# Re-ordering the first stage of a hybrid decoder layer: two channel blocks ahead, two GLU buffers, and taps placed by a modelled time

**Profiler page.** One profiled execution on the slowest core, in us unless ns is written; L12 is line 12 of the kernel. 1 busy time (PEld: TensorE's weight loads), 2 busy tenths in 40 slices (PEclk: granted clock), 3 DMA queues, 4 the chain that ended last, 5 costly groups with the idle time before them and its releaser, 6 DMA issues. The chain is left out here.

```text
span 1675.4 us, 28571 instructions; the slowest of 8 cores (1649.7 to 1675.4 us)
## 1 busy us (share of the span) xinstructions
PE 1151.6 (69%) x8002; PEld 646.9 (39%) x8126; DVE 959.5 (57%) x1957; ACT 757.9 (45%) x1547; POOL 296.4 (18%) x382
## 2 busy tenths in 40 slices
PE   2472928667663588778778667777778777756995
PEld 0231503233331345445445344444444444532442
DVE  0139591256675366567567566676676666553554
ACT  0022220233226376567477466565576566431332
POOL 2001111100000132121121031131131132310333
PEclk9786959878876699899889989988989889556998
DMA  9940515924420401121021121111111202903343
GB/s 148 147 62 14 59 24 103 124 52 77 60 51 0 89 15 29 28 65 29 16 65 29 26 55 29 41 40 29 49 42 32 66 2 41 202 14 128 128 150 124
DMA packets 56682, 104.24 MB, mean 62 GB/s; under 512 B 29720, under 2 KB 39384, under 8 KB 51928
## 3 DMA queue, kind: packets, MB, share of 16 engines
q0 software_dynamic: 23872, 58.86, 22.3%
q1 hardware_dynamic: 32664, 43.56, 9.1%
HBM read 139.97 MB, written 21.28 MB: 96 GB/s over the span
## 5 line engine op out<-in xcount | busy, mean ns | idle before, releaser
L400 PE MATMUL ps<-xT,wsl 128*128 128x512 bf16 (+2 forms) x2898 | 629.5, 364 | 103.7 <-DMA xT<-xt 38.5
L400 PEld LDWEIGHTS ps<-xT,wsl 128*128 128x128 bf16 x3008 | 269.0, 105 | 322.9 <-issue 166.1
L535 DVE SCALAR_TENSOR_TENSOR acc<-pre,pv_sb,acc 128x512 f32<-128x512 f32 x240 | 191.4, 797 | 26.9 <-POOL pre L576 10.7
L1557 ACT CAST Qb<-ps 128x512 bf16<-128x512 f32 x192 | 112.0, 583 | 119.6 <-PE ps L1411 118.3
L1083 DVE SCALAR_TENSOR_TENSOR mixT<-ubuf,pvh,mixT 128x1024 f32<-128x1024 f32 x120 | 153.7, 1281 | 0.2
L1751 PE MATMUL ps<-xT,mixT 128*128 128x512 bf16 x564 | 125.7, 383 | 4.3 <-PEq L1202 3.7
L1584 ACT ACTIVATE ubf<-ps,btk 128x128 bf16<-128x128 f32 x136 | 49.9, 367 | 161.8 <-PE ps L1499 161.4
L1634 DVE TENSOR_TENSOR Yb<-ps,Yb 128x512 bf16<-128x512 f32 x128 | 87.9, 687 | 60.0 <-PE ps L1429 54.4
L1670 DVE SCALAR_TENSOR_TENSOR Sb<-Sf,glb,ps 128x128 bf16<-128x128 f32 x120 | 41.2, 343 | 103.7 <-PE ps L1513 81.5
L386 POOL DMA_DIRECT2D wsl<-w x61 | 35.0, 574 | 341.9 <-PE ps L400 263.6
L1553 ACT CAST Pb<-ps 128x512 bf16<-128x512 f32 x160 | 94.9, 593 | 0.2 <-PE ps L1418 0.2
(11 more groups left out here) (280 smaller groups left out, 2025.8 us busy)
## 6 DMA issues: line engine op xcount, KB each, us to landing
wsl<-w POOLq DMA_DIRECT2D x61, 512.0 KB, 7.1
xr<-xown SPq DMA_DIRECT2D x9, 1024.0 KB, 8.5
y<-yo SPq DMA_DIRECT2D x9, 1024.0 KB, 5.2
Ss<-sdelta SPq DMA_DIRECT2D x8, 1024.0 KB, 5.0
odelta_s<-Ss SPq DMA_DIRECT2D x8, 1024.0 KB, 4.5
xT<-w_out POOLq DMA_DIRECT2D x16, 512.0 KB, 14.4
xT<-xt POOLq DMA_DIRECT2D x3, 2048.0 KB, 59.8
kvc<-ck POOLq DMA_DIRECT2D x8, 512.0 KB, 7.3
```

The costliest lines, as they stand in the source:

```text
L400: m = e.matmul(out=ps[bank][:, 0:n], lhsT=wt[:, k, :], rhs=xT[:, k, c0:c0 + n], start=k == 0, stop=k == 15)
L535: e.scalar_tensor_tensor(out=acc[n % 2][:], in0=pre[n % 2][:, t_:t_ + 512], scalar=qw, in1=acc[n % 2][:], op0=ALU.mult, op1=ALU.add).then_inc(
L1557: e.copy(out=Qb[k % 2][:], in_=v3(ps[1][:, 0:512])).then_inc(s_aa.sem, s_aa.up("Q", G, k))
```

**Starting point.**

| | before |
|---|---|
| median of 3 runs | 1677.61 us |
| profiled execution | 1677.16 us |
| span of its slowest core | 1675.4 us |
| spans of the cores | 1649.7 to 1675.4 us |
| TensorE busy | 1151.6 us (69%) |
| VectorE busy | 959.5 us (57%) |
| ScalarE busy | 757.9 us (45%) |
| GpSimd busy | 296.4 us (18%) |
| last tap of the first stage starts at | 495.6 us |

**Task.**

```python
proj = x @ w_in            # glu_a, glu_b, conv_gate, qkv, dn_gate, beta, decay, mem_q, mem_gate
u  = glu_a * sigmoid(glu_b)
hc = causal_dwconv(u, conv_prev, conv_w)       # width 31, 512 channels
out_conv = silu(layer_norm(hc + conv_b)) * silu(conv_gate)
q, k, v = silu(causal_dwconv(qkv, qkv_prev, qkv_conv_w))   # width 4, 8 heads of 128
o, s_final = gated_delta_rule(l2(q), l2(k), v, g, beta, s0)
out_dn  = rms_norm(o) * silu(dn_gate)
out_mem = softmax(mem_q @ mem_k.T) @ mem_v * silu(mem_gate)    # 4 heads of 128
y = layer_norm(alpha * x + concat(out_conv, out_dn, out_mem) @ w_out)
```

**Change tried.** The order of R1 is made anew: GLU of blocks 0 and 1 first, into two buffers (the second lies in rows of `mixT` that the gates of blocks 2 and 3 fill later), then the memory projections with three gates, then the small decay part, block 2, the keys of head 0, block 3, and the attention of heads 0 to 2 with values and queries beside it. `weave` places the taps among these rounds by running totals of modelled engine times; the sample columns of a tap are a round of their own ("tps"). The gates of blocks 2 and 3, which wait for the last tap, move to the tail beside the LayerNorm. The "us" round moves from GpSimd to VectorE, the transposes of the decays become a round "gT", and the rounds share 6 banks of PSUM in place of 8, the other two being for "mkv" and "small". The last two parts of x and the memory tokens are issued at other points.

```diff
+def weave(main):
+    out, have, tap, tps, us = [], -1, 0, 0, 0
+    pe, dve, dma = 22.0, 40.0, 45.0
+    def one():
+        nonlocal tap, tps, us, dve
+        c, j = divmod(tap, 31)
+        if us == c and j >= 8:
+            out.append(("us", c))
+            us += 1
+        out.append(("tap", c, j))
+        dve += 1.35
+        tap += 1
+        while tps < 31 * c + 31 * (j - 7) // 23:
+            out.append(("tps",) + divmod(tps, 31))
+            tps += 1
+            dve += 0.25
+    for r in main:
+        if r[0] == "gl" and r[2] == 0 and r[1] >= 2:
+            while tap < 31 * (r[1] - 1):
+                one()
...
+        if r[0] == "pt":
+            pe = max(pe, dve)
+        pe += pe_us(r)
+        while tap < 31 * (have + 1) and dve + 1.35 < pe:
+            one()
+        out.append(r)
+        if dve_us(r):
+            dve = max(dve, pe) + dve_us(r)
+        if r[0] == "gl" and r[2] == 2:
+            have = r[1]
+        if r[0] == "sc" and tap < 31 * (have + 1):
+            one()
...
-    fill = [
-        [("bt", j) for j in range(5)] + [("small",)] + stream(k_chunks(0)) + [("rki", 0)],
-        stream(v_chunks(0) + q_chunks(0)) + [("mkv", j) for j in range(4)],
-        [("mkv", j) for j in range(4, 8)] + [("mkT",)] + mem_proj(0) + att(0) + att(1),
-        att(2),
-    ]
-    out = []
-    for c in range(4):
-        out += gl(c) + (spread(fill[c], taps(c)) if len(fill[c]) > 31 else spread(taps(c), fill[c]))
-    return out + spread(ln(0) + ln(1) + ln(2), att(3))
+    cg1, k0 = tile("cg", 1), stream(k_chunks(0))
+    main = gl(0) + gl(1) + mkv(0) + tile("cg", 0) + mkv(1) + tile("mg", 0) + mkv(2) + tile("mg", 1) + mkv(3) + cg1[:1] + mkv(4) + cg1[1:]
+    main += mkv(5) + [("mkT",)] + tile("mq", 0)[:1] + mkv(6) + tile("mq", 0)[1:] + mkv(7) + [("bt", j) for j in range(5)] + [("small",)]
+    main += gl(2) + k0[:12] + [("gT",)] + k0[12:] + [("rki", 0)] + gl(3)
+    main += att(0, stream(v_chunks(0))) + att(1, tile("mg", 2) + tile("mg", 3)) + att(2, stream(q_chunks(0)))
+    return weave(main) + spread(tile("cg", 2) + tile("cg", 3) + ln(0) + ln(1) + ln(2), att(3, []))
...
-BK1 = banks(R1, 0, 8)
+BK1 = banks(R1, 0, 6)
+BK1.update({("mkv", _a, _m): 6 + _m for _a in range(2) for _m in range(2)})
+BK1.update({("small", _m): 6 + _m for _m in range(2)})
...
+            ubufs = [ubuf[:], mixT[:, 2:4, :].rearrange("p a n -> p (a n)").bitcast(F32)[:, 0:1054]]
...
-                for i in (2, 3, 4, 5):
+                for i in (2, 3):
                     x_issue(e, i)
+                e.dma_start(out=mT, in_=memt_d[:, :, :]).then_inc(s_mt.sem, s_mt.up(n=16))
...
+                        if c in (2, 3):
+                            e.wait_ge(s_cd.sem, s_cd.at("tap", 3, 30))
...
-                        if c and j == 0:
-                            e.wait_ge(s_cg.sem, s_cg.at("cst", c - 1))
-                            e.wait_ge(s_cd.sem, s_cd.at("tap", c - 1, 30))
+                        u = ubufs[c % 2]
+                        if c >= 2 and j == 0:
+                            e.wait_ge(s_cd.sem, s_cd.at("cst", c - 2))
+                            e.wait_ge(s_cd.sem, s_cd.at("tap", c - 2, 30))
```

More of the change, by code:

```diff
@@ L96, in spread, with pe_us, dve_us @@
         done = upto
+    return out + extra[done:]
+def pe_us(r):
+    return {"gl": (8.4, 8.4, 2.8)[r[2]] if r[0] == "gl" else 0, "cg": 3.2, "mg": 3.2, "mq": 3.2, "bt": 3.8, "small": 3.0, "mkv": 2.0, "mkT": 0.8,
+            "x": 1.05, "sc": 0.7, "pt": 0.6, "pv": 0.6}.get(r[0], 0.0)
+def dve_us(r):
+    return {"gl": 0.7, "small": 9.0, "tp": 0.85, "sc": 0.9, "pt": 0.9, "pv": 0.4, "ss": 0.3}.get(r[0], 0.0)
+def weave(main):
[18 more added lines that the diff above has]
+                one()
+        if r[0] == "gl" and r[2] == 0 and r[1] or r[0] == "mkv" or r[0] in ("cg", "mg", "mq") and r[2] == 0:
+            dma += 4.2 * (2 if r[0] == "gl" else 1) + (17.0 if r in (("cg", 0, 0), ("mg", 0, 0)) else 0)
+            pe = max(pe, dma)
+        if r[0] == "pt":
[10 more added lines that the diff above has]
+            one()
+    while tap < 124:
+        one()
     return out
@@ L101, in gl, with tile, mkv, att @@
     def gl(c):
[L102 to L110, removed]
+        return [("gl", c, j) for j in range(3)]
+    def tile(nm, i):
+        return [(nm, i, j) for j in range(3)]
+    def mkv(*js):
+        return [("mkv", j) for j in js]
+    def att(h, beside):
         a = []
@@ L114, in att @@
             a += ([("sc", h, s)] if s < 5 else []) + ([("pt", h, s - 1)] if 1 <= s < 6 else []) + ([("pv", h, s - 2)] if s >= 2 else [])
[L115 to L118, removed]
+        return spread(beside, a[:12]) + (spread(tile("mq", h + 1), a[12:]) if h < 3 else a[12:])
     def ln(t):
         return [("lns", t), ("lnv", t), ("lnx", t, 0), ("lnx", t, 1), ("lnm", t, 0), ("lnx", t, 2), ("lnm", t, 1), ("lnx", t, 3), ("lnm", t, 2), ("lnm", t, 3)]
-    fill = [
-        [("bt", j) for j in range(5)] + [("small",)] + stream(k_chunks(0)) + [("rki", 0)],
-        stream(v_chunks(0) + q_chunks(0)) + [("mkv", j) for j in range(4)],
-        [("mkv", j) for j in range(4, 8)] + [("mkT",)] + mem_proj(0) + att(0) + att(1),
-        att(2),
-    ]
-    out = []
-    for c in range(4):
-        out += gl(c) + (spread(fill[c], taps(c)) if len(fill[c]) > 31 else spread(taps(c), fill[c]))
-    return out + spread(ln(0) + ln(1) + ln(2), att(3))
+    cg1, k0 = tile("cg", 1), stream(k_chunks(0))
[4 more added lines that the diff above has]
+    return weave(main) + spread(tile("cg", 2) + tile("cg", 3) + ln(0) + ln(1) + ln(2), att(3, []))
 def b_hops(h, g):
@@ L233, in banks @@
             k += 1
[L234 to L237, removed]
         elif r[0] == "lns":
@@ L240, in banks @@
             out["ln2", r[1]] = first + (k + 1) % n
[L241 to L244, removed]
             k += 2
@@ L651, in program @@
             s_kvc = [sig("kvc_dma%d" % i) for i in range(2)]
-            s_kvo = sig("okv_dma")
+            s_kvo = [sig("okv_dma%d" % i) for i in range(2)]
             s_cp, s_ca, s_cd, s_cg = sig("conv_pe"), sig("conv_act"), sig("conv_dve"), sig("conv_pool")
@@ L685, in _ @@
                     head_sync(e, r)
-                    if r[0] == "us":
+                    if r == ("gl", 0, 0):
+                        e.dma_start(out=usamp[:, :, 0:30], in_=sconv[0]).then_inc(s_us.sem, s_us.up(0, n=16))
+                    elif r[0] == "us":
                         c = r[1]
-                        if c == 0:
-                            e.dma_start(out=usamp[:, :, 0:30], in_=sconv[0]).then_inc(s_us.sem, s_us.up(0, n=16))
-                        e.wait_ge(s_cg.sem, s_cg.at("cst", c))
+                        e.wait_ge(s_cd.sem, s_cd.at("cst", c))
                         e.dma_start(out=oconv_p[c], in_=cst[:]).then_inc(s_co.sem, s_co.up("p", c, n=16))
                         e.dma_start(out=oconv_s[c], in_=usamp[:, :, 8:38]).then_inc(s_co.sem, s_co.up("s", c, n=16))
-                    elif r[0] == "tap" and r[2] == 30 and r[1] < 3:
+                    elif r[0] == "tps" and r[2] == 30 and r[1] < 3:
                         c = r[1] + 1
@@ L697, in _ @@
                         e.dma_start(out=usamp[:, :, 0:30], in_=sconv[c]).then_inc(s_us.sem, s_us.up(c, n=16))
-                    elif r == ("mkv", 0):
+                    elif r[0] == "gT":
                         e.wait_ge(s_sa.sem, s_sa.at("gS6"))
@@ L705, in _ @@
                             e.wait_ge(s_ma.sem, s_ma.at("kvst", a, mc))
-                            e.dma_start(out=(omk, omv)[a][128 * mc:128 * mc + 128, :], in_=pf[mc][:]).then_inc(s_kvo.sem, s_kvo.up(a, mc, n=16))
+                            e.dma_start(out=(omk, omv)[a][128 * mc:128 * mc + 128, :], in_=pf[mc][:]).then_inc(s_kvo[mc].sem, s_kvo[mc].up(a, n=16))
                 e.wait_ge(s_co.sem, s_co.at("s", 3))
-                e.wait_ge(s_kvo.sem, s_kvo.at(1, 1))
+                for mc in range(2):
+                    e.wait_ge(s_kvo[mc].sem, s_kvo[mc].at(1))
                 e.wait_ge(s_gcd.sem, s_gcd.at("s"))
@@ L718, in _ @@
                 w_issue(e, 2)
-                for i in (2, 3, 4, 5):
+                for i in (2, 3):
                     x_issue(e, i)
+                e.dma_start(out=mT, in_=memt_d[:, :, :]).then_inc(s_mt.sem, s_mt.up(n=16))
                 e.memset(mqm[:], 0.0).then_inc(s_mg.sem, s_mg.up("zero"))
-                nxt = NW
+                nxt, ended = NW, set()
                 for r in R1:
                     head_pool(e, r)
[L725 to L735, removed]
+                    if r in (("gl", 1, 2), ("cg", 0, 2)):
+                        x_issue(e, 4 + int(r[0] == "cg"))
+                    elif r[0] == "gT":
+                        kvc_issue(e, 0, 0)
+                        e.wait_ge(s_gcd.sem, s_gcd.at("s"))
+                        kvc_issue(e, 0, 1)
                     elif r[0] == "mkv" and r[1] % 4 == 3:
@@ L740, in _ @@
```

(50 more changed lines are left out.)

**Forecast.** The prediction took TensorE and VectorE taking turns to bound the first stage until its tail, because of one GLU buffer. Its terms, -105 us (middle) + 7 (tail) = -98 on 1677.6, gave 1580 us, range 1540 to 1630.

**Outcome.** The edit saved 2.8% of the run time.

The change makes the kernel faster, by about half of what was forecast: the ratio to the time before is 0.9717, 95% interval 0.9693 to 0.974. That is 47 us of 1677.6, or about 1631 us; the forecast was 1580 us with a range from 1540 to 1630, so the time lies just above it. The median over all six runs, 1648.28 us, is raised by runs in which the cores of one die were slowed; the comparisons leave those out, and the undisturbed ones took 1630.74 to 1631.94 us.

The account below looks back on a forecast made before the run.

Parts of the forecast that it names:

- The keys no longer wait behind a whole channel: First stage, middle: most of TensorE's 64.4 us wait for squares should go.
- With two buffers the 95.4 us should mostly go: First stage: VectorE's 95.4 us wait for the gate of the next channel's GLU should mostly go.
- the stretch of 427 us that was to shrink: First stage before the tail, 70 to 497 us: forecast to take 322 us in place of 427.
- TensorE's 83.0 us for softmax results: First stage: TensorE's wait for softmax results that sit behind taps, counted in the stretch from 70 to 497 us.
- The cause is one buffer: First stage: a channel's GLU can't be written until the taps of the one before it are done.
- The floor of the middle is now VectorE's own work: First stage, middle: VectorE's work bounds it at about 247 us, with TensorE close behind.
- 75 us allowed for all waiting: First stage, middle: allowance for transfers at the start and softmax chains, giving 322 us in place of 427.
- less idling would raise its granted clock: First stage, middle: less idling should give TensorE a better clock than 0.78.
- Weight tiles now follow each other faster: First stage, start: it still waits for transfers, their share 1.08 in the first 70 us; part of the 75 us.
- The softmax chains stay: First stage, middle: waiting on softmax chains remains, as part of the 75 us allowed.
- The tail: End of first stage: takes two gate tiles that wait for the last tap, about 80 us in place of 73.
- The later stages: After the first stage: untouched by the change.

**Why the prediction was half right.**

The main cause of the measured outcome: of TensorE's three large waits in the first stage, the change shortened only one. The wait for the squares of the keys and queries fell from 64.6 to 11.6 us on the same core, 53 us, and the middle of the stage, from the first taps to the start of the tail, fell from 434 to 387 us. The waits for softmax results (55.3 to 51.2 us) and for weight tiles (44.9 to 44.3 us) stayed. No run put the keys and queries alone back behind the taps; their wait is the only large one of TensorE's that moved. What the forecast had too much lies in the two that stayed, worth about 28 and 20 us where runs took them away in part.

- "The keys no longer wait behind a whole channel": right, and the queries gained more. Before, the convolutions of both stood among a block's taps on VectorE, and TensorE had nothing else to do. In the new order no tap stands between the keys', and the queries' stand beside the attention. The wait for keys fell from 31.4 to 8.1 us, that for queries from 33.2 to 3.5.

- "With two buffers the 95.4 us should mostly go", VectorE's wait for the next block's gate: misread. Of the 95.4 us, 46.3 lie before 70 us, outside the stretch of 427 us that was to shrink, and of TensorE's 83.0 us for softmax results 28.0 lie in the tail. From 70 to 497 us, on core 0:

```profile
DVE ubuf L1068 <- ACT sgt L949: 49.1, 6, 20.3
PE ps L895 <- DVE pn L1160: 55.0, 13, 8.6
```

  On core 7 VectorE's wait for the gate in the middle fell from 47.3 to 21.2 us.

- "The cause is one buffer": mostly wrong. With one buffer put back under the new order, the kernel took 1646.8 us in place of about 1631: the second buffer is worth 15 of the 47 us. The first of the two waits that came back, 25.25 us, lies where TensorE waits for weight tiles in any case. The rest, some 32 us, comes with the new order: the wait for squares stayed at 13.2 us with one buffer.

- "The floor of the middle is now VectorE's own work", with 75 us allowed for all waiting: this is the step that failed. The work was right, 247 us forecast and 249 measured. The 75 us, which no row stood behind, were 138: the middle took 387 us in place of 322. The two waits of TensorE that the allowance was meant for, softmax results and weight tiles, alone came to 100 us before and 96 after. Nor does VectorE pace the middle: with the GLU of block 2 moved ahead, the hole at 177 us was filled with 46.70 us of work in place of 8.66, and the kernel gained 10 us; with 47 us of taps left out it gained 17. TensorE, busy 267 us of the 387 and waiting in order for 114 of the rest in six groups of waits, is the engine to add up. The hope that less idling would raise its granted clock came true: 0.83 in the middle, 0.78 before.

- "Weight tiles now follow each other faster": seen, but as a part of a round 75 us and not as a wait on the pacing engine. With the last two 2 MB parts of x left out, the kernel took about 1611 us, 20 us less, and everything from 100 us on came earlier. With half of each memory tile's bytes left out the time did not change, but the queue's busy share had fallen by only 2 to 7 points, where leaving out the parts of x took 28. Whether the tiles wait for their turn behind x or for the load that x adds stays open.

- "The softmax chains stay": true, and dearer than allowed. With TensorE no longer waiting for the softmax results of three heads, and every operation still done, the kernel took 1601 to 1605 us, about 28 us less. VectorE's taps are a part of that wait: with the GLU of block 2 moved ahead it fell from 51.8 to 40.7 us on the same core.

The missing 51 us (98 forecast, 47 measured) are thus of the size of the two prices, 20 and 28 us. They were measured one at a time; that they add up when both are taken away was not tried. The tail was near enough: 74 us, where 80 were forecast. The later stages were left as they were, as forecast.

The Trainium skill, page "DMA: Bandwidth & Descriptors", section "Two DMAs through the same engine are not ordered", says that within one queue of one DMA engine descriptors start in order but are pipelined. The trace agrees with the order: TensorE waited 13.53 us for the tile that was issued at 86.24 us, behind the part of x issued at 63.83, and 5.87 us without that part.

The Trainium skill, page "Perfetto Trace Analysis", section "Roofline", says that a kernel in which neither the matrix work nor the memory traffic is high is bound by latency. The attention stretch agrees in part: the transfers move 66 GB/s there, and the stretch is 24 us shorter once a chain is not waited for, though TensorE is busy 110.04 of 171 us, which is not low.

**What to carry to other kernels.**

When two engines take turns, add up the waits of each in the stretch and ask which engine's waits carry through to the next stage; an engine whose work can't shrink need not be it, and a hole in it may cost little (10 us for a hole of some 40 here). Price an allowance for waits from the rows of those waits, in the stretch that the sum is about. A second buffer is worth only the waits that nothing else would fill (15 us here, for waits of 25 and 26). Large loads that are not needed yet are worth trying behind the small tiles that the pacing engine takes next: without the two parts of x the kernel took 20 us less, but issuing them later was not tried.

**What the runs showed of the hardware that I had not expected.**

A transfer of 256 KB landed 11.6 us after its issue where one of 512 KB took 12.1 us, on a core on which the transfers were busy 0.88 of the time from 64 to 177 us. Halving the bytes of eight tiles took 2 to 7 points from the busy share of their queue from 60 to 190 us, on the three cores looked at; leaving out two parts of x, with twice those bytes, took 28 points (72.9 to 45.3% on core 7). Here bytes alone did not tell what a transfer costs in the queue.

Taking 47 us of work from VectorE in a stretch where it was busy 120 of 171 us gave back 17 us, and taking the softmax wait away left it at 119 of 147 us: here two in-order engines that feed each other were both far from full, and little was to be had from taking work off one of them.

With fewer waits from 64 to 177 us (TensorE busy 82.17 in place of 73.74 us) the granted clock of the stretch was 0.86 in place of 0.79, on the same core.
